# Finishing the mixture of dilations inside the last attention stage: one load of factors per head, sums finished in place, pooling in chunks

### Which function is being tuned?

```python
def layer(h, p):                     # h (2, 8192, 2048) f32
    proj = rms_norm(h, norm_mix_g) @ w_in              # 2048 -> 5120: u_pool | q | k | v
    u_pool, q, k, v = split(proj, (512, 1536, 1536, 1536))
    y_pool = pool_mixer(u_pool)      # 4 groups of 128 channels: mean over the last 2, 4, 8, 16
                                     # tokens minus the token, times a 128x128 matrix and a scale
    # 12 heads of 128 in 3 groups of 4: (window, dilation) = (128, 1), (512, 4), (2048, 16);
    # in each group a band of 128 steps with a bias, softmax sums and log-denominator lse
    outs, lses = per_group(dilated_window_attention, q, k, v, rel_bias)
    alpha = softmax(lses, over the 3 groups)           # a factor per position and head slot
    y_attn = concat(outs * alpha)
    h = h + concat([y_pool, y_attn]) @ w_out
    hn = rms_norm(h, norm_ffn_g)
    h = h + (silu(hn @ w_gate) * (hn @ w_up)) @ w_down     # 2048 -> 5632 -> 2048
    h = h + sigmoid(rms_norm(h, norm_ple_g) @ w_ple_gate) * (p @ w_ple_proj)
    return rms_norm(h, final_norm_g)
```

### What was edited?

- The key rows of the halo for dilation 1 are projected for all four heads in one step (KH), a stage earlier, and copied in.
- Statistics are stored in token order, so that one transfer brings a head's tile (32 partitions) in place of eleven; the factors of a whole head are loaded by one transfer.
- FB is split by group: 12 steps a head, each one product and one multiplication, spread over 6 to 8 slots (the last head's over 2). Products for dilation 4 and 16 are written in place over the loaded sums (as bf16), those of dilation 1 into one of two buffers; loads and stores of sums alternate over two buffers.
- Pooling goes by 16 chunks of 512 tokens from slot 2 to slot 36, with two chunk buffers, the last 16 columns carried from chunk to chunk.
- The products of the first output slab take the channel blocks 7, 11, 15 and 0 last and wait for them there. The second slab of output weights goes to another slot, after the last K; two residual loads stand ahead of the third slab and two ahead of the fourth.

```diff
-RING3 = (0, 2, 3, 1)
+RING3 = (0, 3, 2, 1)
+OUT_K = tuple(k for k in range(1, 16) if k not in (7, 11, 15)) + (7, 11, 15, 0)
...
-    fill.update(spread(head_groups(0, 0), (24, 25, 26, 27, 28, 31, 32, 33, 34)))
+    fill.update(spread([("KH",)] + head_groups(0, 0), (23, 24, 25, 26, 27, 31, 32, 33, 34)))
...
-    order += [("V", 0, b) for b in range(17)]
+    order += [("V", 0, 0), ("UH",)] + [("V", 0, b) for b in range(1, 17)]
     fill, extra = {}, {}
     for j in range(3):
-        fill.update(spread(head_groups(0, j + 1), [8 * j + n for n in (0, 0, 1, 1, 2, 3, 4, 5, 6)]))
-    for j in range(4):
-        extra.setdefault(8 * j + 10, []).append(("ST", 0, j))
+        fill.update(spread(head_groups(0, j + 1), [8 * j + n for n in (0, 0, 1, 2, 3, 4, 5, 6)]))
+    for j in range(3):
+        extra.setdefault(8 * j + 9, []).append(("ST", 0, j))
         extra.setdefault(8 * j + 12, []).append(("FAC", j))
-        for q in range(4):
-            extra.setdefault(8 * j + 14 + q, []).append(("FB", j, q))
-    pool = {
-        24: [("UH",), ("U", 3, 0)], 25: [("U", 3, 1)], 26: [("U", 3, 2)], 27: [("U", 3, 3)],
-        28: [("U", 2, 0), ("POST", 3, 0)], 29: [("POST", 3, 1), ("MIX", 3, 0)],
-        30: [("U", 2, 1), ("POST", 3, 2), ("MIX", 3, 1)], 31: [("POST", 3, 3), ("MIX", 3, 2)],
-        32: [("U", 2, 2), ("MIX", 3, 3)], 33: [("U", 2, 3)],
-        34: [("U", 1, 0), ("POST", 2, 0)], 35: [("U", 1, 1), ("POST", 2, 1), ("MIX", 2, 0)],
-        36: [("U", 1, 2), ("POST", 2, 2), ("MIX", 2, 1)], 37: [("U", 1, 3), ("POST", 2, 3), ("MIX", 2, 2)],
-        38: [("U", 0, 0), ("MIX", 2, 3), ("POST", 1, 0)], 39: [("U", 0, 1), ("POST", 1, 1), ("MIX", 1, 0)],
-        40: [("U", 0, 2), ("POST", 1, 2), ("MIX", 1, 1)], 41: [("U", 0, 3), ("POST", 1, 3), ("MIX", 1, 2)],
-        42: [("MIX", 1, 3), ("POST", 0, 0), ("POST", 0, 1), ("MIX", 0, 0), ("POST", 0, 2), ("MIX", 0, 1),
-             ("POST", 0, 3), ("MIX", 0, 2), ("MIX", 0, 3)],
-    }
-    for k in range(24, 36):
-        fill.setdefault(k, []).extend(pool[k])
+        for n in range(12):
+            k = 8 * j + 14 + (2 * n // 3 if j < 2 else n // 2)
+            extra.setdefault(k, []).append(("FB", j, n // 3, n % 3))
+    extra.setdefault(33, []).append(("ST", 0, 3))
+    extra.setdefault(36, []).append(("FAC", 3))
+    for n in range(12):
+        extra.setdefault(38 + n // 6, []).append(("FB", 3, n // 3, n % 3))
+    for n, k in enumerate((2, 5, 7, 10, 13, 15, 18, 21, 23, 26, 29, 32, 33, 34, 35, 36)):
+        c, q = 3 - n // 4, n % 4
+        fill.setdefault(k, []).append(("U", c, q))
+        extra.setdefault(k + 1, []).append(("POST", c, q))
+        extra.setdefault(k + 2, []).insert(0, ("MIX", c, q))
...
-            yb = sb(sx, "yb", [128, 3, 512], BF16)
-            cal = sb(sx, "cal", [128, 2, 3, 128], F32)
-            frow = [sb(sx, f"frow{i}", [32, 512], BF16) for i in range(2)]
+            frow = sb(sx, "frow", [32, NT], BF16)
+            split = sb(sx, "split", [32, 9, 64], BF16)
+            y0 = [sb(sx, f"y0_{i}", [128, 512], BF16) for i in range(2)]
+        ys = [n[:, :, :].bitcast(BF16)[:, :, 0:512] for n in nums]
...
-                u0 = sb(sx, "u0", [128, 16 + NT], F32)
+                u = [sb(sx, f"u{i}", [128, 528], F32) for i in range(2)]
+                pooled = [sb(sx, f"pooled{i}", [128, 512], BF16) for i in range(2)]
+                mo = [sb(sx, "mo0", [128, NT], BF16), None]
...
-                    _, j, q = s
-                    if (j, q) == (0, 0):
+                    _, j, q, g = s
+                    if s == ("FB", 0, 0, 0):
                         pe.wait_ge(const_pool.sem, const_pool.when("s"))
-                    pe.wait_ge(frow_in[q % 2].sem, frow_in[q % 2].when((j, q)))
-                    for g in range(3):
-                        bk = group(s + (g,))
-                        pe.matmul(bk[:, :], sel[:, g, :], frow[q % 2][:, :], start=True, stop=True
-                                  ).then_inc(fill.sem, fill.tick(s + (g,)))
+                    pe.wait_ge(frow_in.sem, frow_in.when(j))
+                    bk = group(s)
+                    pe.matmul(bk[:, :], sel[:, g, :], frow[:, q * 512:(q + 1) * 512], start=True, stop=True
+                              ).then_inc(fill.sem, fill.tick(s))
...
+            def out_first(b, wv):
+                key = ("out", 0, 0, b)
+                bk = group(key)
+                for kk in OUT_K:
+                    if (b, kk) == (0, OUT_K[0]):
+                        pe.wait_ge(mix0_in.sem, mix0_in.when())
+                    elif kk == 7 and b % 4 == 0:
+                        pe.wait_ge(fin_dve.sem, fin_dve.when((3, b // 4, 2)))
+                    elif (b, kk) == (0, 0):
+                        pe.wait_ge(copy_act.sem, copy_act.when(("MIX", 0, 3)))
+                    t = pe.matmul(bk[:, :], hnT[:, kk, b * 128:(b + 1) * 128], wv[:, kk, :],
+                                  start=(kk == OUT_K[0]), stop=(kk == OUT_K[-1]))
...
-                    ve.wait_ge(nums_in[q % 2].sem, nums_in[q % 2].when((j, q)))
-                    ve.wait_ge(num_act.sem, num_act.when((0, j, 3)))
+                    _, j, q, g = s
                     direct = j == 3 and q < 2
+                    if g == 0:
+                        ve.wait_ge(num_act.sem, num_act.when((0, j, 3)))
+                        if direct and q == 0:
+                            ve.wait_ge(fill.sem, fill.when(last_pv))
+                        elif not direct and (j or q >= 2):
+                            prev = (j, q - 2) if q >= 2 else (j - 1, q + 2)
+                            if prev[0] < 3:
+                                ve.wait_ge(y_out[q % 2].sem, y_out[q % 2].when(prev))
+                    elif g == 1:
+                        ve.wait_ge(nums_in[q % 2].sem, nums_in[q % 2].when((j, q)))
+                    src = nums[q % 2][:, g - 1, :] if g else num0[j % 2][:, q * 512:(q + 1) * 512]
                     if direct:
-                        ve.wait_ge(fin_dve.sem, fin_dve.when((2, 3, 2)))
-                    elif (j, q) != (0, 0):
-                        prev = (j, q - 1) if q else (j - 1, 3)
-                        if prev in ((3, 1),):
-                            prev = (2, 3)
-                        ve.wait_ge(y_out.sem, y_out.when(prev))
-                    for g in range(3):
-                        src = num0[j % 2][:, q * 512:(q + 1) * 512] if g == 0 else nums[q % 2][:, 2 - g, :]
-                        dst = hnT[:, 4 + 4 * g + j, q * 512:(q + 1) * 512] if direct else yb[:, g, :]
-                        ve.wait_ge(fill.sem, fill.when(s + (g,)))
-                        ve.tensor_tensor(out=dst, in0=src, in1=bank[place[s + (g,)]][:, :], op=ALU.mult
-                                         ).then_inc(fin_dve.sem, fin_dve.tick((j, q, g)))
+                        to = hnT[:, 7 + 4 * g, q * 512:(q + 1) * 512]
+                    else:
+                        to = ys[q % 2][:, g - 1, :] if g else y0[q % 2][:, :]
+                    ve.wait_ge(fill.sem, fill.when(s))
+                    ve.tensor_tensor(out=to, in0=src, in1=bank[place[s]][:, :], op=ALU.mult
+                                     ).then_inc(fin_dve.sem, fin_dve.tick((j, q, g)))
...
+                    po.wait_ge(fill.sem, fill.when(("K", 0, 3, 3)))
+                elif n == 2:
                     po.wait_ge(fill.sem, fill.when(("U", 0, 3)))
-                elif n == 2:
-                    po.wait_ge(fill.sem, fill.when(("MIX", 0, 3)))
-                    po.wait_ge(post_dve.sem, post_dve.when((0, 3)))
+                    load_h0(0)
+                    load_h0(1)
                 elif n == 3:
+                    load_h0(2)
+                    load_h0(3)
...
-                if (j, q) >= (0, 2):
-                    prev = (j, q - 2) if q >= 2 else (j - 1, q + 2)
-                    sy.wait_ge(fin_dve.sem, fin_dve.when(prev + (2,)))
+                if (j, q) == (0, 0):
+                    sy.wait_ge(fill.sem, fill.when(("V", 0, 16)))
+                    for o in num_out:
+                        sy.wait_ge(o.sem, o.when())
+                prev = (j, q - 2) if q >= 2 else (j - 1, q + 2)
+                if prev[0] == 3:
+                    sy.wait_ge(fin_dve.sem, fin_dve.when((3, prev[1], 2)))
+                elif prev[0] >= 0:
+                    sy.wait_ge(y_out[q % 2].sem, y_out[q % 2].when(prev))
...
+                    store_stat(g, j)
+                    if g == 0:
+                        if j == 0:
+                            load_sums(0, 0)
+                            load_sums(0, 1)
+                        sy.wait_ge(stat_out.sem, stat_out.when((0, j, 1)))
+                        sy.dma_start(out=cal[:, :, :, :].rearrange("p e g n -> p (e g) n"),
+                                     in_=stat_d[j].rearrange("e g (p n) -> p (e g) n", p=32)
+                                     ).then_inc(fac_in.sem, fac_in.tick(j, 16))
...
```

(104 more changed lines are left out.)

158 lines of the change are left out of this document (73 added, 85 removed).

### What does the profiler show before the change?

How to read it: one execution, slowest core, us unless ns; L and a number is a source line. 1 busy time by engine, 2 the same in 40 slices (tenths; PEclk the granted TensorE clock), 3 DMA queues, 4 the chain that set the end, 5 groups by cost and what they waited for, 6 DMA issues and landing times.

```text
span 3389.2 us, 41350 instructions; the slowest of 8 cores (3362.1 to 3389.2 us)
## 1 busy us (share of the span) xinstructions
PE 3182.2 (94%) x16028; PEld 1507.6 (44%) x16028; DVE 941.9 (28%) x1289; ACT 608.8 (18%) x1101; POOL 232.5 (7%) x295
## 2 busy tenths in 40 slices
PE   4999999996678999999999999989999999999997
PEld 2545555453223444444444444434444444444443
DVE  3451514234552211102102124522021121021245
ACT  3441513222210300000000004303000000000143
POOL 3310000000000000000000000100000000000000
PEclk9999999997789999999999999999999999999999
DMA  8333821404469353454445435893534544454352
GB/s 212 137 119 53 117 40 39 78 5 71 89 152 178 63 87 58 79 88 72 73 80 86 74 62 97 203 207 63 88 59 78 87 73 74 78 87 76 60 96 100
DMA packets 241066, 308.25 MB, mean 91 GB/s; under 512 B 8512, under 2 KB 219632, under 8 KB 232816
## 3 DMA queue, kind: packets, MB, share of 16 engines
q0 software_dynamic: 194128, 204.67, 38.2%
q1 hardware_dynamic: 46752, 100.94, 10.4%
HBM read 469.27 MB, written 32.59 MB: 148 GB/s over the span
## 4 chain that ended last, share of the span: by engine, by line
PE 88%; DMA 5%; DVE 2%; issue 2%; ACT 2%; another core or an unknown queue 1%; SPq 0%; POOL 0%; DVEq 0%; ACTq 0%; POOLq 0%
PE bank L779 36%; PE bank L739 29%; PE bank L634 12%; PE bank L652 7%; DMA wr<-w_out 1%; DMA wr<-w_in 1%; PE bank L718 1%; PE bank L753 1%; DMA mix_d<-yb 1%; ACT hnT L924 1%; DMA frow<-f_d 1%; PE bank L617 1%; PE bank L684 1%; PE bank L672 1%
## 5 line engine op out<-in xcount | busy, mean ns | idle before, releaser
L779 PE MATMUL bank<-hnT,wr 128*128 128x512 bf16 x5632 | 1217.5, 379 | 3.9 <-ACT hnT L924 3.9
L779 PEld LDWEIGHTS bank<-hnT,wr 128*128 128x128 bf16 x5632 | 550.0, 98 | 668.0 <-issue 4.1
L739 PE MATMUL bank<-wr,act 128*128 128x512 bf16 x2816 | 610.7, 379 | 0.0
L739 PE MATMUL bank<-wr,hnT 128*128 128x512 bf16 x2048 | 464.6, 385 | 26.4 <-DMA wr<-w_out 25.0
L934 ACT ACTIVATE sg<-bank 128x512 f32<-128x512 f32 x240 | 143.0, 596 | 1746.7 <-PE bank L779 1590.7
L1184 DVE TENSOR_TENSOR act<-sg,bank 128x512 bf16<-128x512 f32 x176 | 121.0, 688 | 1094.7 <-PE bank L779 1094.7
L739 PEld LDWEIGHTS bank<-wr,act 128*128 128x128 bf16 x2816 | 274.7, 98 | 330.3
L634 PE MATMUL bank<-xnT,wr 128*128 128x512 bf16 x1792 | 408.8, 382 | 9.7 <-DVE xnT L983 6.7
L1151 DVE TENSOR_TENSOR h<-bank,h 128x512 f32<-128x512 f32 x320 | 220.3, 691 | 604.5 <-PE bank L739 551.7
L739 PEld LDWEIGHTS bank<-wr,hnT 128*128 128x128 bf16 x2048 | 201.4, 99 | 272.9 <-issue 41.4
L634 PEld LDWEIGHTS bank<-xnT,wr 128*128 128x128 bf16 x1792 | 174.9, 98 | 203.8 <-issue 17.1
(11 more groups left out here) (104 smaller groups left out, 1405.6 us busy)
## 6 DMA issues: line engine op xcount, KB each, us to landing
wr<-w_gate POOLq DMA_DIRECT2D x22, 2048.0 KB, 15.6
wr<-w_up POOLq DMA_DIRECT2D x22, 2048.0 KB, 22.7
wr<-w_down POOLq DMA_DIRECT2D x24, 1536.0 KB, 13.5
x<-xh SPq DMA_DIRECT2D x32, 1024.0 KB, 5.7
wr<-w_in POOLq DMA_DIRECT2D x10, 2048.0 KB, 23.0
wr<-w_out POOLq DMA_DIRECT2D x8, 2048.0 KB, 40.5
wr<-w_pg POOLq DMA_DIRECT2D x8, 2048.0 KB, 22.8
out<-h SPq DMA_DIRECT2D x16, 1024.0 KB, 5.0
```

The source lines that it names most:

```text
L739: t = pe.matmul(bk[:, :], src[:, kk, :], wv[:, kk, :], start=(kk == 0), stop=(kk == nk - 1))
L779: t = pe.matmul(bk[:, :], wv[:, kc, (fl % 4) * 128:(fl % 4 + 1) * 128], hnT[:, kc, s * 512:(s + 1) * 512], start=(kc == 0), stop=(kc == KC ...
```

### How long did it take before?

| what | value |
|---|---|
| time, median of 3 runs (lowest to highest) | 3530.77 us (3395.7 to 3569.04) |
| time of the profiled execution | 3390.39 us |
| its span on the slowest core (all cores 3362.1 to 3389.2) | 3389.2 us |
| TensorE busy | 3182.2 us, 94% |
| VectorE / ScalarE / GpSimd busy | 941.9 / 608.8 / 232.5 us |
| TensorE on the chain that ended last | 88% |
| granted TensorE clock, cores 0 to 7 | 0.977 to 0.983 |

### Faster or slower?

Change in run time: +0.40%.

The change does not pay: the ratio of the changed kernel to the kernel before is 1.0040, with a 95% interval of 1.0028 to 1.0052. The medians are 3406.32 us after (3402.75 to 3999.84, 8 runs) and 3396.03 us before (3389.59 to 3881.5, 8 runs); the ratio leaves out executions in which some cores ran at a lower granted clock, so it and not the medians is compared throughout. The profiled execution has a span of 3403.2 us against 3389.2, 14 us more.

The account below looks back on a forecast made before the run. TensorE was taken to be limited by waits and slow clock, not its own work, in the 300 us dilation-1 stage. 184 + 25 + 20 = 229 us there; 3390 - 71 - 10 is 3309, stated as 3312 us, range 3270 to 3365.

Parts of the forecast that it names:

- the waits that the prediction had named: TensorE waits in the dilation-1 stage: 45.2 us for factor rows, 10.5 us for a pooled chunk, 7.9 us behind the store buffer.
- Idle TensorE time can be won in the stage: In the 300 us dilation-1 stage, 116 us are idle time or slow clock, and part of that comes back.
- 184 us of work: Estimated TensorE work of the whole dilation-1 stage, scaled to full clock at 0.216 us a product.
- 45 us beside it: Allowance added to the dilation-1 stage's work: 25 us for stalls and 20 us for a tail.
- where the sum gave 71: Gain expected in the dilation-1 stage: 229 us in place of 300, 71 us less.
- 229 us: Forecast length of the dilation-1 stage: 184 + 25 + 20 us, against 300 us before.
- 25 us for stalls of VectorE: Dilation-1 stage: 25 us allowed for in-order VectorE stalls and for stores and loads of sums that wait on each other.
- 20 us for a tail: End of the dilation-1 stage: 20 us stay, as the last head's factors go through memory behind 2.3 MB of mixed rows.
- 10 us from the output stage: Some 10 us gained there by starting a weight slab and the residual loads earlier, against a 13.9 us wait.
- the 81 us of the sum: The whole forecast gain: 71 us from the dilation-1 stage and 10 us from the output stage.
- The rival named in the prediction: SyncE's one-line queue blocks each head 20 us, VectorE stands too: 3390 us or a little over; no chance of its own.

### Why was the prediction wrong?

- **The main cause.** From 860 us on the stage was held up by transfers that ran beside bulk loads, and no longer by the waits that the prediction had named; the change itself brought that about. Pooling, spread through the stage, now ends before the last head does, and its last projection releases four loads of the residual (the x that is added to the output products) and a slab of output weights, 10 MB, at 959.73 us; before, such loads began at 989.62 us. The last head still has three trips through memory to make: factors out, factors in, sums in. Its store of factors, 36 KB, took 38.65 us where the median of the four heads is 1.7 us, and TensorE stood 45.7 us on it. The store had three loads of mixed rows (finished rows of the attention, 2.3 MB) ahead of it on its own queue and landed within 6 us of the last of them on every core: the slowest took 38.4 us on the profiled core, and 8.3 us where the 10 MB were held back until the factor rows were in. With the 10 MB held back until the last product of the attention, the three trips took 8.10, 2.24 and 7.81 us and the output projection began at 981.20 us in place of 1030.52.
- **Idle TensorE time can be won in the stage: right up to its middle.** The prediction put 184 us of work into a 300 us stage and expected the waits to shrink. Up to 860 us they did: 141.53 us of products in 155 us, 28 us more than before, at a clock of 0.94 against 0.85.
- **184 us of work, taken at full clock, and 45 us beside it: not reached with the bulk held back either.** With the residual and three of the four slabs held back until the last product of the attention, the output stage began 26 us earlier than before (972.25 us), where the sum gave 71. Of the 272.25 us from 700 us on TensorE was busy 208.87, at a mean granted clock of 0.85, and idle 63; 33.4 us of the idle time were waits for pooling. One slab and the mixed rows were still loaded in that stretch, and no run took these away, so how far 229 us was within reach stays open.
- **25 us for stalls of VectorE and for stores and loads of sums that wait on each other: too small.** From 860 to 925 us TensorE lost 39 us in one stretch (24 us before). VectorE was busy only 27.38 us of it; a store of sums of 15.24 us, a statistics store of 17.19 us and 16 us more for sums came one behind the other on SyncE's queue, beside two slabs. The change loads the second slab there. With that slab moved away the same stretch had 38.46 us of products in place of 26.24. How much of the rest is bandwidth and how much the one-line order of that queue was not separated.
- **20 us for a tail, since the last head's factors go through memory behind 2.3 MB of mixed rows: the step that failed.** The trip was seen, its company was not. The tail was 70 us, because the residual loads, which the prediction counted as a gain since they start earlier, ran beside it. Mixed rows alone ahead of the store made it 5.9 to 9.6 us, GpSimd's loads alone beside it 9.2 to 13.5 us, both together 31.9 to 38.9 us. The Trainium skill, page "DMA: Bandwidth & Descriptors", section "Issuing engines are not separate DMA queues", says that transfers started by different engines run on the same 16 DMA engines and interleave; the runs agree, with 9.2 to 13.5 us for a store that had no mixed rows ahead of it on its own queue.
- **10 us from the output stage: 17.2 us came, in part by luck.** It ran 117.7 us without a wait, against 134.9 us with a wait of 13.9 us. But its weights were there in time because it began 32 us late: where it began earlier than before, with the bulk held back, it waited 28.6 and 27.0 us for a slab.
- **What the sum left out: the bulk has a length of its own.** The last pooling projection lets it start, and the last slab is needed 61 us into the output stage. In the kernel before it is four residual loads and three slabs, 14 MB, issued from 989.62 us on, and TensorE's wait for the last slab ended at 1073.82 us. In the changed kernel, with four residual loads and two slabs (12 MB) held back to 982.11 us, that wait ended at 1070.78; with a third slab held back too, from 973.13 us, at 1071.84. So an output stage that started 17 or 26 us earlier waited for it 28.6 or 27.0 us, and the kernel took 1.0020 and 1.0004 of the time before. If that length stays, the most that a better front could bring is the 30 us by which the release moved in the change, an estimate from these starts, and not the 81 us of the sum; the changed kernel had that release and spent it on its own tail. The first slab of the feed-forward part was issued before these waits ended (at 1029.54 us in the kernel before, at 1011.82 with the 12 MB held back), so a part of the length may be that slab's; no run separated it.
- **The rival named in the prediction** (SyncE's queue blocks by about 20 us a head, 3390 us or a little over) came nearest in time and place, but the blocking was one stretch of some 60 us and one of 70, each where bulk loads run, and not a toll of every head. Nor was the queue's order enough: with the last head's factors put ahead of the mixed rows the kernel took 1.0051 of the time before.
- **Residual alone.** With the first half's residual left out of both kernels they took 0.9969 and 0.9966 of the time before, so its loads are why the change is slower. Why it is not faster even then is not shown. The store of factors still took 24.2 us on the slowest core, beside the third slab and behind the mixed rows, and no run took those away as well.

### What carries over to other kernels?

When a stage gets denser, list what its end releases, and ask which small transfers are then still under way: here a chain of short trips through memory took as long as the bulk beside it made it, and ordering one trip ahead only handed the wait to the next. Add the length of the bulk itself, from what frees its memory to what first needs it; where that length spans the stretch, expect from filled idle time ahead of it no more than the bulk's earlier start. A first trace with all bulk held back tells both numbers at once: how long the chain takes without it, and how long the bulk.

### What did the hardware show?

Slowness from two queues did more than add. The last head's store of factors took 5.9 to 9.6 us behind 2.3 MB of mixed rows on its own queue, 9.2 to 13.5 us beside 10 MB on GpSimd's queue, and 31.9 to 38.9 us with both. The traces show how: with both, the slowest load of mixed rows ahead of the store took 27.1 to 38.5 us over the eight cores, against 8.2 to 10.0 us without the 10 MB, and the store landed within 6 us of it. The bulk slowed what the store stood behind.

The cores are not alike under such load, though all run the same program. Without the residual the last store of factors took 20.2 to 24.2 us on cores 0, 3, 4 and 6 and 12.2 to 13.4 us on cores 1, 2, 5 and 7, one of each neighbouring pair. With the second slab moved as well it was the same four, 15.6 to 20.9 us against 7.8 to 11.1 us; each is one execution, both on one chip.
